# Mixer's first FFN as seven products over 768 tokens

**Profile.** The page is one execution under the profiler, slowest core; times in us unless marked ns, Lnnn a source line. Parts: engine busy times, 40 slices in busy tenths (PEclk is TensorE's granted clock), DMA queues, the critical chain, the costliest instruction groups (busy, mean ns, idle before and its releaser), DMA issues.

```text
span 3021.8 us, 39933 instructions
## 1 busy us (share of the span) xinstructions
PE 2979.3 (99%) x16914; PEld 2503.1 (83%) x16914; DVE 1816.0 (60%) x2690; ACT 1221.7 (40%) x1907; POOL 262.0 (9%) x207
## 2 busy tenths in 40 slices
PE   8999999999998999999999999999999999999998
PEld 6766899977666899978888888888888887889997
DVE  4576676764656577762322325576868695476676
ACT  4554344444535354441111124443333335254444
POOL 0232000020330000010000001010101021000000
PEclk9999999999999999999999999999999999999999
DMA  5114443221124433221211112121212123313322
GB/s 187 45 46 164 169 151 108 105 104 70 43 100 153 154 111 105 93 83 57 70 57 65 69 55 100 56 87 60 87 60 87 60 105 125 126 67 109 105 102 80
DMA packets 45074, 285.40 MB, mean 94 GB/s; under 512 B 5135, under 2 KB 5663, under 8 KB 19424
## 3 DMA queue, kind: packets, MB, share of 16 engines
q1 hardware_dynamic: 42480, 269.77, 25.1%
q0 software_dynamic: 2416, 13.09, 1.2%
HBM read 277.04 MB, written 5.79 MB: 94 GB/s over the span
## 4 chain that ended last, share of the span: by engine, by line
PE 92%; DVE 3%; ACT 3%; POOL 1%; issue 1%; DMA 0%; DVEq 0%; SPq 0%; POOLq 0%; ACTq 0%
PE ps L845 21%; PE ps L846 21%; PE ps L847 21%; PE ps L1099 6%; PE ps L1101 6%; PE ps L1100 6%; PE ps L1017 2%; PE ps L938 1%; PE ps L1030 1%; PE ps L1044 1%; PE ps L923 1%; ACT whi L1327 1%; DVE wlo L1893 1%; ACT A1h L1389 0%; PE ps L1024 0%
## 5 line engine op out<-in xcount | busy, mean ns | idle before, releaser
L1893 DVE TENSOR_TENSOR wlo<-wraw,whi 128x2048 fp32r<-128x2048 f32 (+2 forms) x221 | 435.3, 1970 | 251.2 <-ACT whi L1327 251.0
L1327 ACT ACTIVATE whi<-wraw 128x2048 fp32r<-128x2048 f32 (+2 forms) x221 | 361.3, 1635 | 455.0 <-PE ps L847 411.4
L845 PE MATMUL ps<-A1h,whi 128*128 128x512 f32 x1328 | 530.6, 400 | 9.7 <-DVE A1l L1912 8.4
L847 PE MATMUL ps<-A1h,wlo 128*128 128x512 f32 x1328 | 518.5, 390 | 0.0
L846 PE MATMUL ps<-A1l,whi 128*128 128x512 f32 x1328 | 518.4, 390 | 0.0
L845 PEld LDWEIGHTS ps<-A1h,whi 128*128 128x128 f32 x1328 | 250.7, 189 | 65.9 <-issue 12.6
L847 PEld LDWEIGHTS ps<-A1h,wlo 128*128 128x128 f32 x1328 | 249.8, 188 | 53.1
L846 PEld LDWEIGHTS ps<-A1l,whi 128*128 128x128 f32 x1328 | 250.4, 189 | 50.1 <-issue 2.2
L1099 PE MATMUL ps<-A1h,whi 128*128 128x256 f32 x684 | 194.5, 284 | 0.9 <-DVE wlo L1893 0.8
L2367 DVE SCALAR_TENSOR_TENSOR CA<-YIN,vec,CA 128x512 f32<-128x512 f32 x238 | 191.2, 803 | 6.9
L1101 PE MATMUL ps<-A1h,wlo 128*128 128x256 f32 x684 | 193.5, 283 | 0.0
(11 more groups left out here) (480 smaller groups left out, 6816.6 us busy)
## 6 DMA issues: line engine op xcount, KB each, us to landing
wraw<-wstream SPq DMA_DIRECT2D x159, 1024.0 KB, 4.9
MW<-wstream SPq DMA_DIRECT2D x34, 1024.0 KB, 6.4
wraw<-wstream SPq DMA_DIRECT2D x42, 768.0 KB, 4.3
wraw<-wstream SPq DMA_DIRECT2D x34, 640.0 KB, 3.9
wraw<-wstream SPq DMA_DIRECT2D x4, 960.0 KB, 4.8
hk<-gd POOLq DMA_DIRECT2D x1, 2560.0 KB, 13.2
X<-xT SPq DMA_DIRECT2D x4, 512.0 KB, 7.8
sx<-X POOLq DMA_DIRECT2D x1, 2048.0 KB, 7.6
```

What stands on the lines that cost most here:

```text
L845: mm(o, l[0], r[0], start=start, stop=False)
L847: return mm(o, l[1], r[0], start=False, stop=stop)
L1327: act(whi[i_ % 2][:, 0:n], wraw[i_ % 2][:, 0:n], ACT.Copy, bias=0.0, scale=1.0).then_inc(ev("hi", i_).by(act_whi), 1)
L1893: tt(wlo[i_ % 2][:, 0:n], wraw[i_ % 2][:, 0:n], raw(whi[i_ % 2][:, 0:n]), SUB).then_inc(ev("lo", i_).by(dve_wlo), 1)
```

**Old kernel.**

| what | before |
|---|---|
| median of 3 runs | 3022.89 us (3022.82 to 3023.75) |
| the profiled execution | 3023.58 us, its span 3021.8 us |
| TensorE matmul busy | 2979.3 us (99%), 16914 instructions |
| VectorE busy | 1816.0 us (60%) |
| ScalarE busy | 1221.7 us (40%) |
| GpSimd busy | 262.0 us (9%) |
| mean DMA rate | 94 GB/s |

**Computes.**

```python
def swiglu(x, w_in, w_out):
    a, b = jnp.split(x @ w_in, 2, axis=-1)
    return (jax.nn.silu(a) * b) @ w_out
...
h = h + 0.5 * g1 * swiglu(modulate(h, norm_ffn1, sh1, sc1), w_ffn1_in, w_ffn1_out)
hc = hc + 0.5 * g1c * swiglu(modulate(hc, norm_ffn1, sh1c, sc1c), w_ffn1_in, w_ffn1_out)
```

**Change tried.** In `f2`, panels 3 to 21 are computed as seven products too. x and the context stand side by side as 768 tokens, in halves of 384: the right half is x's last 128 tokens and the 256 of the context. Panels 0 to 2 stay plain, in a new order, while VectorE and ScalarE make the mixed tokens. The high and low parts of the mixed weights' second half are kept where x's last 128 tokens lie, which are copied away first. The context's plain gates, its down panels and two products of each wide panel take the other four PSUM banks, and the modulations beside `ln1`, ahead of the first block's FFNs, use five banks, not seven.

```diff
-SEVEN = {"f0": 3, "f1": 3, "f3": 3}
+SEVEN = {"f0": 3, "f1": 3, "f2": 3, "f3": 3}
...
-        return [(j, j, "c") for j in (0, 1)] + [(j, j, "x") for j in (0, 1)] + [(j, j, t) for j in js[2:] for t in tags]
+        return [(0, 0, "c"), (1, 1, "c"), (0, 0, "x"), (1, 1, "x"), (2, 2, "c"), (2, 2, "x")] + [(j, j, "b") for j in js[3:]]
+    if name == "f2":
+        return [(jj, j, "b") for jj, j in enumerate(js)]
...
-        PB, OB, AB, ZB = (Ring(x, uses, clock) for x in (banks[:4], banks[4:], banks[:7], banks[7:]))
+        PB, OB, AB, CB, ZB = (Ring(x, uses, clock) for x in (banks[:4], banks[4:], banks[:7], banks[2:7], banks[7:]))
...
-        HIDC = (sb("HIDCh", [128, 6, 256], R + 8, F32R), sb("HIDCl", [128, 6, 256], R + 14, F32R))
+        HIDX = (sb("HIDXh", [128, 6, 768], R + 82, F32R), sb("HIDXl", [128, 6, 768], R + 100, F32R))
...
+        W2, T2l = (sb(n, [128, 8, 768], R + 8, dt) for n, dt in (("W2", F32), ("T2l", F32R)))
+        T2h = [sb(f"T2h{i}", [128, 4, 384], R + x, F32R)[:, :, :] for i, x in enumerate((32, 38, 66, 72))]
+        B22 = (sb("B22h", [128, 4, 384], R + 44, F32R), sb("B22l", [128, 4, 384], R + 50, F32R))
+        tokens_of = {"f2": token_sums(T2h, quarters_of(T2l, 384), quarters_of(W2, 384)),
...
+        whole_of = {"f0": X[:, :, :], "f1": X[:, :, :], "f2": W2[:, :, :], "f3": W3[:, :, :]}
+        mix_of = {n: tuple(x[:, 0:8, 384:512] if n == "f2" else x[:, 0:4, 256:512] for x in A1) for n in SEVEN}
...
-                ring = OB if point[0] in ("f0", "f1", "ffn2", "f3") else AB
+                ring = OB if point[0] in ("f0", "f1", "ffn2", "f3") else CB if point[0] == "ln1" else AB
...
+                    if name == "f2":
+                        return lambda k: tuple(w[:, 4 * (q - 2) + k, :] for w in mix_of[name])
                     return lambda k: tuple(w[:, 2 * (q - 2) + k // 2, 128 * (k % 2):128 * (k % 2) + 128] for w in mix_of[name])
 
                 def tokens(k0, n0):
-                    return lambda k: op.at(k0 + k, n0, n0 + 256)
+                    if (name, n0) == ("f2", 384):
+                        return lambda k: tuple(x[:, k, :] for x in B22)
...
+                def wide_first(j):
+                    i, one = index["gu", name, j], OB.take("one", name, j)
+                    PB.take("up right", name, j)
+                    e.wait_ge(one.before, ev("lo", i))
+                    block(one.ap[:, 0:384], own(i, 1), tokens(0, 0), True).then_inc(ev("first", name, j).by(product), 1)
+
+                def wide_fifth(j):
+                    five = OB.take("five", name, j)
+                    e.wait_ge(five.before, ev("mix lo", name, j, 1), ev("tokens lo", name, 1))
+                    block(five.ap[:, 0:384], mixed(3), mixed_tokens(1), True).then_inc(five.full.by(product), 1)
+
+                def wide_others(j, opening):
+                    i, one, right = index["gu", name, j], OB.of("one", name, j), PB.of("up right", name, j)
+                    if opening:
+                        wide_fifth(j)
+                    e.wait_ge(ev("seeded", name, j))
+                    block(one.ap[:, 0:384], own(i, 0), tokens(4, 0)).then_inc(one.full.by(product), 1)
+                    e.wait_ge(ev("mix lo", name, j, 1), ev("tokens lo", name, 2))
+                    block(right.ap[:, 0:384], mixed(2), mixed_tokens(2)).then_inc(ev("sixth", name, j).by(product), 1)
+                    if not opening:
+                        wide_fifth(j)
+                    ev("used mix", name, j, 1).same(ev("sixth", name, j) if opening else OB.of("five", name, j).full)
+                    gate_right = PB.take("gate right", name, j)
+                    e.wait_ge(ev("gate seeded", name, j), ev("mix lo", name, j, 0), ev("tokens lo", name, 3))
+                    block(right.ap[:, 0:384], mixed(1), mixed_tokens(3)).then_inc(right.full.by(product), 1)
+                    e.wait_ge(ev("right rows"))
+                    left = PB.take("up left", name, j)
+                    block(gate_right.ap[:, 0:384], mixed(0), tokens(4, 384)).then_inc(gate_right.full.by(product), 1)
+                    ev("used mix", name, j, 0).same(gate_right.full)
+                    if (name, j) in follower:
+                        wide_first(follower[name, j])
+                    e.wait_ge(ev("up seeded", name, j), ev("tokens lo", name, 4))
+                    block(left.ap[:, 0:384], own(i, 2), mixed_tokens(4)).then_inc(left.full.by(product), 1)
+                    used(Panel(("gu", name, j)), left.full)
+
+                if name == "f2":
+                    return wide_first, wide_others
...
-                    b = PB.hold("gate", name, tag, j)
+                    b = OB.hold("gate", name, tag, j)
...
+                             **{"between": lambda: first(leader[name, g + 1])} if opens else {"ring": OB} if tag == "c" else {})
+                        if (name, f, tag) == ("f2", 6, "x") and g < 3:
+                            first(leader[name, g + 1])
...
+            def mixed_high(name, j, h):
+                was = earlier.get((name, j))
+                e.wait_ge(ev("mixed", name, j, 3 - h), ev("used mix", name, was, h) if was else
+                          ev("upper half read", name) if h and name != "f2" else ev("used", index["gu", name, j] - 1))
+                to = mix_of[name][0] if h else third_fourth[0]
+                act(to, wraw[index["gu", name, j] % 2][:, 1024 * h:1024 * h + 1024].rearrange("p (a b) -> p a b", b=to.shape[-1]),
+                    ACT.Copy, bias=0.0, scale=1.0).then_inc(ev("mix hi", name, j, h).by(act_whi), 1)
...
+            def wide(name, streams, ring, last):
...
+                def seed(j):
+                    one, right = OB.of("one", name, j), PB.of("up right", name, j)
+                    e.wait_ge(ev("first", name, j), right.before)
+                    act(right.ap[:, 0:384], one.ap[:, 0:384], ACT.Copy, bias=0.0, scale=1.0).then_inc(ev("seeded", name, j).by(act_out), 1)
+
+                def silu_left(j):
+                    b, q = OB.of("one", name, j), ring.take("sil", name, "b", j)
+                    e.wait_ge(b.full, q.before)
+                    act(q.ap[:, 0:384], b.ap[:, 0:384], ACT.Silu, bias=0.0, scale=1.0).then_inc(b.free.by(act_out), 1)
+
+                def seed_gate(j):
+                    b, right = PB.of("gate right", name, j), PB.of("up right", name, j)
+                    e.wait_ge(ev("sixth", name, j), b.before)
+                    act(b.ap[:, 0:384], right.ap[:, 0:384], ACT.Copy, bias=0.0, scale=1.0).then_inc(ev("gate seeded", name, j).by(act_out), 1)
+
+                def keep_fifth(j):
+                    five, q = OB.of("five", name, j), fives[name].take("five kept", name, j)
+                    e.wait_ge(five.full, q.before)
+                    act(q.ap, five.ap[:, 0:384], ACT.Copy, bias=0.0, scale=1.0).then_inc(five.free.by(act_out), 1)
+                    q.full.same(five.free)
+
+                def seed_up(j):
+                    b, right = PB.of("up left", name, j), PB.of("up right", name, j)
+                    e.wait_ge(right.full, b.before)
+                    act(b.ap[:, 0:384], right.ap[:, 0:384], ACT.Copy, bias=0.0, scale=1.0).then_inc(ev("up seeded", name, j).by(act_out), 1)
+
+                def silu_right(j):
+                    b, q = PB.of("gate right", name, j), ring.of("sil", name, "b", j)
+                    e.wait_ge(ev("gate summed", name, j))
+                    act(q.ap[:, 384:768], b.ap[:, 0:384], ACT.Silu, bias=0.0, scale=1.0).then_inc(b.free.by(act_out), 1)
+                    q.full.same(b.free)
+
+                def gated(j, jj, g):
+                    q = ring.of("sil", name, "b", j)
+                    e.wait_ge(ev("gated left", name, j), *((PB.of("dn", name, t, g - 1, 7).full for t in "xc") if g else ()))
+                    act(HIDX[0][:, jj, :], q.ap, ACT.Copy, bias=0.0, scale=1.0).then_inc(ev("high", "hidm", jj, g).by(act_out), 1)
+                    ev("high", "hidc", jj, g).same(ev("high", "hidm", jj, g))
+
+                def rows():
+
+                    e.wait_ge(ready(opX1, 7))
+                    for x, y, to in zip(A1, UC1, B22):
+                        act(to[:, :, 0:128], raw(x[:, 4:8, 384:512]), ACT.Copy, bias=0.0, scale=1.0)
+                        last_ = act(to[:, :, 128:384], raw(y[:, 4:8, :]), ACT.Copy, bias=0.0, scale=1.0)
+                    last_.then_inc(ev("right rows").by(act_out), 1)
+
                 for g, js in enumerate(HIDDEN):
+                    for jj, j, tag in gate_turns(name, g, js, "xc"):
+                        if tag == ("x" if j < 2 else "c" if j == 2 else "b"):
                             at("gu", name, j)
+                        if tag != "b":
+                            if (j, tag) == (2, "x"):
+                                token_high(name, 3)
+                                token_high(name, 4)
+                                mixed_high(name, 3, 1)
+                                seed(3)
```

(202 more changed lines are left out.)

133 lines of the change are left out of this document (50 added, 83 removed).

**Predicted.** TensorE was taken to bound the kernel where the change acts. The terms summed as 3022.9 - 39.5 + 2 = 2985.4 us; predicted were 2985.0 us, 8 times in 10 between 2981 and 2992.

**After the run.** The edit saved 1.5% of the run time.

The changed kernel takes 2978.28 us (2977.27 to 2979.78, four runs) against 3022.86 us before, now the median of four runs; the ratio is 0.9853, 95% interval 0.9837 to 0.9868. That is 44.6 us less.

A forecast was written before the change was run, and what follows sets the result against it.

The forecast's parts named there:

- bank change: In the first block, five PSUM banks for the modulations beside `ln1`: put at nothing.
- main term: Mixer's first FFN, gate and up panels: 14.56 us instead of 16.64, 2.08 less in each of 19, 39.5 us in all.
- No wait in the steady panels: Wide panels of the mixer's first FFN: VectorE needs about 10.5 of 14.56 us, 72%, so no wait expected.
- The case in which the copies between PSUM banks hold up each panel by 2.5 us: Wide panels: copy order makes TensorE wait, gain eaten, about 3031 us; slower as a whole got 0.03.
- opening panel: Start of the wide panels: mixed weights wait for the panel before; with the token sums 1 to 3 us in all.

**Why the prediction missed its range.**

The time fell from 3022.86 to 2978.28 us for two causes of different kind. The larger is the seven products: put into the kernel without the bank change they gave 29.3 us (2993.27 us). The smaller is the bank change, five PSUM banks and not seven for the modulations beside `ln1`: alone in the kernel before it gave 13.3 us (3009.32 us). The forecast, 2985.0 us with a range from 2981 to 2992, had the first at 37.5 us, with its main term right and its opening too cheap, and the second at nothing.

**The size of the main term held.** Forecast were 14.56 us for a panel, from 84 matmuls at 0.173 us for 384 columns, a figure interpolated between the distances of 256 and 512 columns. The trace after has panels of 14.55 and 14.56 us with TensorE busy throughout. Against 16.64 us before that is 39.5 us over 19 panels, all of it on the path that sets the end. Less the 9.1 us that the opening cost (below) that leaves 30.4 us; between two marks around the FFN that both kernels have, the trace shows 31.1 us less.

**No wait in the steady panels: held.** VectorE was estimated at 10.5 us per panel; it is busy 9.9 us of 14.56, in part because the low part of a panel now takes 1.76 us and not the 2.29 counted. The profile lists no wait of TensorE between 1370 us and the end of the FFN. The case in which the copies between PSUM banks hold up each panel by 2.5 us did not come about; its time, about 3031 us, left out the 2 us put on the opening.

**The opening panel, put at 1 to 3 us, was mis-sized.** TensorE waited 6.65 us there for the low part of panel 3's mixed weights, and 0.56 us at the seventh product. The first 12 matmuls behind the long wait took 4.01 us instead of 12 x 0.1733 = 2.08, at a granted clock of 0.51, which is the 1.2 GHz level of the two. Together 6.65 + 0.56 + 1.93 = 9.1 us. The forecast gave as reasons that the mixed weights overwrite x's last tokens, and the token sums; its 1 to 3 us did not rest on the order of the queues. On VectorE the low parts of all four token sums and the four mixing additions stood ahead of the part that TensorE needed. With VectorE's mixing moved ahead of those low parts, ScalarE's first conversion of the mixed weights ahead of the high parts of the last two token sums, and nothing taken out, the wait was 0.86 us, the clock stayed at 1.00, and the kernel took 2970.01 us, 8.3 us less. That shows the order of the queues as the cause, and not the sharing of storage, which can account for the 0.86 us at most.

**The bank change, put at nothing, was worth 13.3 us. This step carried the time out of the range.** The prediction looked only at the mixer's FFN. In the kernel before, TensorE stood idle for 2.32 and 6.57 us at the first two gate tiles of the second layer's FFN, and for 1.3 us at the first layer's. The modulations beside `ln1` were taken from a ring of seven PSUM banks, among them the two that these gates need next. The banks came free when ScalarE and VectorE had read them, and VectorE did so at 932.55 us, behind sixteen operations that make the FFN's operand. Beside the idle time the clock dropped, and it did so as the 2.32 us wait ended: its grant was 1.00 up to 925 us, 0.61 in the next microsecond and 0.50 from 926 to 938 us, and the matmuls of 512 columns started 0.43 us apart until about 939 us, not 0.227. With five banks, without those two, the first gate waits 0.23 us, for its operand, at a clock of 1.00. The wait of 6.57 us is the second longest of TensorE's in the whole span of the kernel before, some 360 us ahead of the FFN that the forecast looked at.

Two pages of the Trainium skill bear on both. The Trainium skill's page "PSUM — Partial Sum Buffer", section "Engine vs sequencer instructions", says: "ScalarE/VectorE/GpSimdE queues are strict FIFO." The traces agree: four small reads, 0.59 us together, waited about 10 us behind work that did not need them, and moving operations up the queues of VectorE and ScalarE took 5.8 us off TensorE's wait. The Trainium skill's page "TensorE: Matmul & The Clock Gate", section "HAM oscillation — how this bites in real kernels", says that idle gaps of TensorE, there in waits for DMA, make the matmuls behind them start cold. The traces agree: the grant fell to 0.50 behind the 2.32 us gap and stayed there through the 6.57 us one, and it was 0.51 behind 6.65 us of idling; behind 0.86 us it was 1.00.

The two errors partly cancelled: 13 us of gain were left out, and 6 to 8 us of loss. That is why the time missed the range by only 3 us, and the closeness is luck: without the bank change the kernel took 2993.27 us, above the range, and with the opening reordered 2970.01 us, 11 us below it.

**What to carry to other kernels.**

A change of several parts is priced part by part, and a part that seems incidental is looked up in the waits of the whole span; a PSUM bank lent to small work is free only when the reader's queue reaches it, here some 10 us after the small matmuls. Where a new scheme starts up, write the queues of the helping engines in order and see which entry the bottleneck waits for: 8.3 us lay in the order alone. An idle stretch of TensorE is charged with the slow matmuls behind it too, here 1.9 us behind 6.65 us.

**What the runs showed of the hardware that was not expected.**

The idle time was not the whole price: the 6.65 us at the opening cost 1.9 us more in slow matmuls, and without the two waits at the second layer's FFN `f1`, 8.9 us in all, the stretch from the first matmul on token sums of the first layer's FFN `f0` to that of `f1` became 12.2 us shorter. The clock there fell as the shorter wait ended, 2.32 us long and behind small modulation matmuls, so the matmuls between the two waits were slow already; behind the 1.31 us wait at `f0` the matmuls kept their 0.23 us. At the lower clock 384 columns started 0.320 us apart, at the higher 0.1733 us: a little less than twice.
